# The order of VectorE's page transposes and score maxima in a paged latent-attention stage

## The diff under test

In the loop over the batches in VectorE's stream, turn_pages(b, 0) moves ahead of the second-half work of the batch before (find_top(b-1, 1), lay_tops, finish), and turn_pages(b, 3) moves behind find_top(b, 0) and find_all_top(b-1), ahead of weigh(b-1). No other engine's stream is changed, and neither is the code behind the loop.

```diff
--- before.py
+++ after.py
@@ -1038,22 +1038,23 @@
                 nc.vector.tensor_tensor(sel, sel, ident[:, 3 * NQ:4 * NQ], ALU.add).then_inc(preset, 1)
                 dve.wait_ge(preset, 17)
                 for b in range(DB):
+                    turn_pages(b, 0)
                     if b:
                         find_top(b - 1, 1)
                         lay_tops(b - 1)
                     if b > 1:
                         finish(b - 2)
-                    turn_pages(b, 0)
                     if b == 0:
                         turn_pages(b, 1)
                     keep_queries(b)
                     if b:
                         turn_pages(b, 1)
                     turn_pages(b, 2)
-                    turn_pages(b, 3)
                     find_top(b, 0)
                     if b:
                         find_all_top(b - 1)
+                    turn_pages(b, 3)
+                    if b:
                         weigh(b - 1)
                 find_top(DB - 1, 1)
                 lay_tops(DB - 1)
```

## The program it belongs to

```
c_past = cache_latent[j, page_table]      # 8 sequences x 32 pages x 128 keys x 256
kr_past = cache_krope[j, page_table]      # 8 sequences x 32 pages x 128 keys x 64
c_all, kr_all = concat(c_past, c_s), concat(kr_past, kr_s)
s = q_lat . c_all + q_rope . kr_all       # 8 heads x 4 tokens against 4096 + 4 keys
p = softmax(s * SCALE, masked)
o = p . c_all                             # the latent rows are keys and values
```

## The kernel as it stood

| what | value |
|---|---|
| runs before | 2225.9, 2216.49, 2211.53 us; median 2216.49 |
| the profiled execution | 2225.9 us, span 2224.3 us (the slowest of the three) |
| busy over the span | TensorE 90%, VectorE 38%, ScalarE 23%, GpSimd 10% |
| the sampled attention | about 342 to 530 us of the span |
| HBM traffic over the span | 69 GB/s; in the two slices of 55.6 us from 389 us on 231 and 223 GB/s |

### Profiler output for the unedited kernel

How to read it: one execution, slowest core, us unless ns; L and a number is a source line. 1 busy time by engine, 2 the same in 40 slices (tenths; PEclk the granted TensorE clock), 3 DMA queues, 4 the chain that set the end, 5 groups by cost and what they waited for, 6 DMA issues and landing times. The chain is left out here.

```text
span 2224.3 us, 49727 instructions
## 1 busy us (share of the span) xinstructions
PE 2007.1 (90%) x21586; PEld 1718.3 (77%) x21586; DVE 846.8 (38%) x1192; ACT 504.9 (23%) x831; POOL 219.6 (10%) x355
## 2 busy tenths in 40 slices
PE   4779997888959999998799999999989879999995
PEld 3546775555759999998477778888865679999995
DVE  3132337772152322233823423555533152322333
ACT  1112331121033211222123312222210033212222
POOL 0000304520000000000003302232310000000000
PEclk7879997888979999999899999999957989999997
DMA  3021703882122232222122300000002222232321
GB/s 110 14 61 39 179 1 101 231 223 79 38 86 84 85 102 71 84 78 67 39 58 68 84 19 4 8 13 8 13 8 68 66 67 87 86 102 76 99 70 42
DMA packets 239712, 156.74 MB, mean 70 GB/s; under 512 B 34280, under 2 KB 226479, under 8 KB 239408
## 3 DMA queue, kind: packets, MB, share of 16 engines
q1 hardware_dynamic: 230820, 146.19, 23.1%
q0 software_dynamic: 6144, 6.30, 1.3%
q10 hardware_dynamic: 2572, 1.65, 0.3%
HBM read 148.76 MB, written 5.34 MB: 69 GB/s over the span
## 5 line engine op out<-in xcount | busy, mean ns | idle before, releaser
L1110 PE MATMUL ps<-ffn_xh,ffn_wh 128*128 128x280 f32 (+1 forms) x1408 | 295.3, 291 | 27.8 <-DVE ffn_xl L1116 27.8
L1110 PE MATMUL ps<-ffn_xh,ffn_wl 128*128 128x280 f32 (+1 forms) x1408 | 296.1, 292 | 0.0
L1110 PE MATMUL ps<-ffn_xl,ffn_wh 128*128 128x280 f32 (+1 forms) x1408 | 294.3, 291 | 0.0
L1110 PEld LDWEIGHTS ps<-ffn_xh,ffn_wh 128*128 128x128 f32 x1408 | 224.7, 190 | 29.4 <-issue 29.4
L1110 PEld LDWEIGHTS ps<-ffn_xh,ffn_wl 128*128 128x128 f32 x1408 | 224.0, 190 | 0.0
L1110 PEld LDWEIGHTS ps<-ffn_xl,ffn_wh 128*128 128x128 f32 x1408 | 223.6, 190 | 0.0
L1116 DVE TENSOR_TENSOR ffn_wl<-wa,ffn_wh 128x1024 fp32r<-128x1024 f32 x88 | 107.7, 1225 | 220.4 <-ACT ffn_wh L1194 220.4
L1110 PE MATMUL ps<-ffn_hid_h,ffn_wl 128*128 128x280 f32 (+1 forms) x704 | 147.0, 290 | 0.0
L1110 PE MATMUL ps<-ffn_hid_h,ffn_wh 128*128 128x280 f32 (+1 forms) x704 | 146.6, 289 | 0.0
L1110 PE MATMUL ps<-ffn_hid_l,ffn_wh 128*128 128x280 f32 (+1 forms) x704 | 146.3, 289 | 0.0
L1194 ACT CAST ffn_wh<-wa 128x1024 fp32r<-128x1024 f32 x88 | 91.7, 1044 | 198.6 <-PE ps L1110 198.6
(11 more groups left out here) (338 smaller groups left out, 3291.4 us busy)
## 6 DMA issues: line engine op xcount, KB each, us to landing
wa<-in_ffn_w_gate SPq DMA_DIRECT2D x44, 512.0 KB, 3.7
wa<-in_ffn_w_up SPq DMA_DIRECT2D x44, 512.0 KB, 3.7
arena<-in_cache_latent SPq DMA_DIRECT2D x128, 128.0 KB, 3.6
wb<-in_ffn_w_down SPq DMA_DIRECT2D x16, 768.0 KB, 4.9
wb<-in_cache_latent SPq DMA_DIRECT2D x80, 128.0 KB, 3.1
wb<-in_ffn_w_down SPq DMA_DIRECT2D x16, 640.0 KB, 4.4
wa<-in_cache_latent SPq DMA_DIRECT2D x48, 128.0 KB, 3.2
wa<-in_attn_w_o SPq DMA_DIRECT2D x8, 512.0 KB, 4.3
```

What stands on the lines that cost most here:

```text
L1110: mm = nc.tensor.matmul(dst[:, s, 0:n_half], a[:, c * P:(c + 1) * P], b[:, c, s * n_half:(s + 1) * n_half], start=first and n == 0, stop=l ...
```

## Forecast, written ahead of the run

TensorE's in-order stream was taken to bound the attention stage. Six longer periods (+ 23.6 us), batch 0 (+ 5.5) and batch 7 (+ 4.2) gave + 33.3 on 2216.5: 2249.8, say 2250 us, range 2232 to 2262.

## Measured

Change in run time: +1.6%.

The changed kernel takes 2254.85 us (median, 2254.11 to 2255.45), the kernel before 2218.49 us beside it; the ratio is 1.0165, with a 95% interval of 1.0136 to 1.0194. That is 36.4 us more against 33.3 forecast, inside the range of 2232 to 2262.

What follows compares the result with a forecast made beforehand.

Steps and rivals of the forecast that it cites:

- a serial chain: End of score(b,0), maxima, group 3's transposes and start of score(b,1) run in series: 5.21 us, against 0.35 to 0.40.
- ScalarE's queue: Before turn_probs: DMA issues on ScalarE no longer hold its exponents, giving back 1.4 us per batch.
- a slow mix: turn_probs to next batch's start: 6.51 us at full clock, 7.82 with mix's first half slow; 6.9 taken.
- The hole: TensorE's pause between score(b,0) and score(b,1): 5.21 us end to start, grown by 4.86; idle about 4.8.
- find_top(b,1) at M + 15.9 to 16.0: VectorE's second-half maxima, timed from M, when score(b,0) starts; they queue behind next batch's group 0; before, M + 9.55.
- The pages of group 0: Next batch's rope pages, issued by ScalarE, release VectorE at M + 12.98; group 0 is turned by M + 15.9.
- The slow second scores: score(b,1) after a standstill takes 6.09 us instead of 4.55, ending at M + 15.85 instead of M + 14.3.
- The rest of the period: From find_top(b,1): 3.8 us to turn_probs, then 6.9 to the next M; period 26.7 us instead of 22.76.
- Batch 0: First batch: score(0,1) starts 4.6 us later, plus up to 1.5 for the clock; + 5.5 us taken.
- Rival A: Group 0's pages land by M + 11.4 and TensorE's clock holds: period 24.7, + 20.5 us, 2237 us; chance 0.20.
- Rival B: Second scores and mix slow in every batch, + 39.5 us, or pages later, + 45: 2256 to 2262; chance 0.14.
- Rival C: Late pages, late exponents and slow mixes, together 20 us, offset the stage's new pauses: no change, 2216 us; chance 0.04.

Runs made afterwards that it cites:

- part 1 alone: Against the kernel before, only turn_pages(b,3) moved behind find_top(b,0) and find_all_top(b-1), turn_pages(b,0) left in place: 2255.05 us, ratio 1.0164.
- part 1 alone and the hole filled: Kernel before with only turn_pages(b,3) moved, plus 18 extra constant matmuls on TensorE ahead of score(b,1): 2241.38 us, ratio 1.0092.
- the hole filled: Changed kernel, both moves, plus 18 extra constant matmuls with unread results on TensorE ahead of score(b,1): 2246.47 us, ratio 1.0124 to the kernel before.
- part 2: Against the kernel before, only turn_pages(b+1,0) moved ahead of find_top(b,1), group 3 left in place: 2241.25 us, ratio 1.0106.
- a shorter path: Kernel before with all rope pages issued by GpSimd's queue, none by ScalarE's: 2218.12 us against 2219.79, ratio 0.9988.

## Looking back

### Why the prediction was right, and which terms were off

The period grew by 4.01 us, and the two traces say where. find_top(b,1) starts at M + 16.55 on average instead of M + 10.43 (M + 9.55, which the prediction takes for today's, is the start in a clean batch; over the six it was 9.55 to 13.23). From there to turn_probs it is 3.87 us instead of 5.08, and from turn_probs to the next M 6.36 instead of 7.24: + 6.12 - 1.21 - 0.88. This is the mechanism forecast, a serial chain that costs, and ScalarE's queue and a slow mix that give part of it back. Its terms one by one:

- *The hole.* "Sum 5.21 us from end to start", "score(b,1) at 9.76": measured 5.23 and 9.77 in five of seven batches (5.20 and 5.57 in the others). Right, and part 1 alone carries it.
- *find_top(b,1) at M + 15.9 to 16.0.* It came at 16.55 on average (15.94 to 17.54). Here both terms were mis-sized. The pages of group 0 were taken at M + 12.98; VectorE was released at M + 12.0 on average (10.96 to 12.84), so group 0 was done at M + 14.9. The slow second scores were taken at 6.09 from one row behind a 2.04 us wait; behind 5.2 us they took 6.0 to 7.3, 6.59 on average. So the later of the two was TensorE in every batch, not the pages, and the maxima did not start "at once behind the transposes" but 0.6 to 2.6 us after them.
- *The rest of the period.* find_top to turn_probs 3.87 (taken 3.8), turn_probs to the next M 6.36 (taken 6.9). The 6.9 rests on a misreading: the 6.51 us of 454.19 to 460.70 were not "at full clock", the granted clock in that stretch of the kernel before was 0.78 (row below, columns as in the earlier trace rows). At full clock this work takes 5.56 us, as in batches 1 and 2 after the change (395.67 to 401.23, clock 1.00); the other four took 6.68 to 6.79. 16.55 + 3.87 + 6.36 = 26.78; the two misses, + 0.55 and - 0.54, cancel by luck, which is why 26.7 fits so well.

```profile
454.19:460.70 6.51, 6.51 (x74) 3.73 (x74) 6.48 (x9) 1.32 (x3) 2.98 (x6) 0.78 1.02 238
```

- *Batch 0.* 6.66 us instead of 5.5: its pause, 4.57 us idle, slowed score(0,1) by the full 1.5, where the sum had taken 0.9 for the clock, and turn_probs and mix together took 7.07 us, against 6.80 before. This is the largest miss of the sum.
- *Rival A* (early pages, full clock, + 20.5). The pages were indeed about a microsecond early, but the clock did not hold. With part 1 alone and the hole filled no page stands in front of find_top(b,1) and the clock holds over the second scores; that kernel is 23.7 us slower than before, its stage 18.3 us longer, near A's 20.5. So A's price was about right, and what it lacked was its second condition.
- *Rival B* was right on the second scores and wrong on mix. The rule of the Trainium skill (TensorE: Matmul & The Clock Gate, "HAM oscillation") holds here in the way that each idle hole of the changed kernel was followed by slow scores, 6.59 us on average over the six periods at a granted clock of 0.61 to 0.74, and none ran at the lower clock with the hole filled. mix did not go slow in every batch: it ran at full clock in two of the six.
- *Rival C* (not slower) needed the hole to cost 2.5 us or less more than before; it cost 4.87 more (9.77 against 4.90 from half to half).
- *The parts.* The prediction put the loss down to part 1's chain and let part 2 lie beside it. Part 1 alone, 2255.05, bears that out. It did not say what part 2 costs by itself, 23.6 us.

That the stage's slowing comes from the dependency, with the lower clock behind the idle hole it makes, and not from the pages or ScalarE's queue is shown by the runs. Why the rope pages landed a microsecond earlier after the change was not tried; the lower load of the DMA engines would explain it, and that is argued only.

### What to carry to other kernels

When a step of one engine is moved behind another that waits for a second engine, write down that second engine's next instruction: if it needs the moved step, the two engines run in turns, and the price per turn is the sum of the durations between them, which rows gave here to a tenth of a microsecond, and on top of it what the idle engine loses in clock behind the pause, which was nearly half of the loss here. Two moves that push the same instruction don't add; measure each alone, and look for what one is covering for the other before improving either. A moved step may also be what a third engine's DMA issues hang on, as find_all_top was here.

### What the runs showed of the hardware

- Eighteen 128 x 128 matmuls of constants in a 5.2 us hole kept TensorE's granted clock over the following scores at 1.00 in all eight batches (4.55 us in six of them), where it was 0.61 to 0.76 behind the idle hole (5.9 to 7.3 us); the filling itself took 4.18 us, and the scores started 9.77 us behind M as without it.
- With its DMA engines 0.89 to 0.97 busy in three of its windows, this stage answered a shorter path by going in turns: 18.8, 26.8, 20.0, 27.3, 18.8 and 28.9 us for six equal periods, with the mean at 23.4 us where it was 22.8.
